# A hybrid gated-DeltaNet and attention block: two elementwise steps move from GpSimd to VectorE

## The chip, the cores and the metric

The kernel runs on one core of one Trainium2 chip. A core has TensorE (matmuls and transposes, PE in the profile), VectorE (DVE), ScalarE (ACT), GpSimd (POOL) and the DMA queues. The metric is the device time of one execution in microseconds (us). Three runs of the kernel before are known. Their median is compared with that of the changed kernel.

## The reference

One layer over 2048 tokens of width 1024. A normed input is projected; part of the columns go through a short causal convolution into a gated delta rule with four heads of width 128, part into a sliding-window attention with eight query heads; the joined outputs are projected and added to the input, and a squared-ReLU MLP follows.

```python
qkv = silu(causal_conv(concat([gq, gk, gv]), conv_w))
beta = sigmoid(gb); g = -exp(a_log) * softplus(ga + dt_bias)
# delta rule, a chunk of tokens at a time; gc = cumsum(g), decay[i, j] = exp(gc_i - gc_j)
a = where(strict, (k * beta) @ k.T * decay, 0)          # strictly lower triangular
lower = a + eye
u = solve(lower, v * beta); w = solve(lower, k * beta * exp(gc))
qk = (q @ k.T) * decay; q_dec = q * exp(gc)
v_new = u - w @ state; o = q_dec @ state + qk @ v_new
# attention over a window, ALiBi, a learned sink; then
x = x + concat([rmsnorm(o) * silu(z), o_attn]) @ w_out
x = x + square(relu(rmsnorm(x) @ w1)) @ w2
```

## The kernel before, in words

The 2048 tokens are four groups of 512 (a loop of the program, `g` = 0 to 3), and a group is four tiles of 128 tokens. In a group the program first runs the input projections in units of 24 matmuls (each float32 product as three products of a high and a low part), then the mixing stage, then the output projection and the MLP, again in units. ScalarE makes the high part of each unit's weights (`w_h`), VectorE the low part (`w_l`).

The mixing stage takes the four tiles in two passes, `q` = 0 and `q` = 1, with two tiles, `a` = 0 and `a` = 1, side by side. For the delta rule it inverts a triangular 128x128 matrix a head, by doubling. Its first factor `xi` is written by VectorE from `at` with a mask (`inverse_start`); then the identity `I` must be added to it. TensorE transposes the sum into the PSUM bank from which ScalarE copies `ti` (`p_t0`, L1248; the copy at L555). After that come six levels: TensorE multiplies `at` by `ti` (L1077, ps<-ti,at), VectorE masks the product into `d1` (L952), TensorE multiplies that by `xi` (ps<-d,xi), VectorE adds it to `ti` (L966), and TensorE transposes `ti` (L1280), which ScalarE copies to `xi` (L564). After the levels, q multiplied by its decay (`q_tile` times `eg`) meets the state in `state_and_out`.

The attention is threaded through the same stage in steps: a table names at which point of a pass step k stands, and each engine carries out its part of it. At step k TensorE makes the scores of pair k (`sc`), VectorE scales and masks them (`ss`, L875), finds maximum and its negative (L878, L880), ScalarE takes the exponentials, VectorE the reciprocal of the sum of pair k-1 (L887, L889), GpSimd scales the exponentials `pp` of pair k-1 (L320), and TensorE transposes `pp` of pair k-2 (`pt`, L1194) and multiplies those of pair k-3 by the values (`ov`). Pass q = 0 carries steps 0 to 9, pass q = 1 steps 10 to 18. Step 0 stands at the point "gram", step 1 at "query"; in q = 1 "before" has step 10, "gram" step 11 and "query" step 12.

Each engine's order is that in which its code is written; waits are on semaphores. `x0a` says that `xi` is masked, `x0` that the identity is in it, `qd_r` that q is decayed. In the q = 0 pass alone one weight unit is prepared inside the stage, at "query": ScalarE casts `w_h` after its exponentials of step 1, and VectorE's `w_l` (L656) stands in its queue ahead of the first mask of level 0 (L952).

Of the kernel before, what the change touches and what calls it, by code (L numbers as in the profile page):

```python
# [32 lines left out]
ALU = mybir.AluOpType  # L33
# [3 lines left out]
P = 128  # L37
# [58 lines left out]
def build(nc, x, w, par, con, bias, out):  # L96
    with ExitStack() as ctx:
        def sb(name, shape, dt=F32, scope=ctx):
            return scope.enter_context(nc.sbuf_tensor(name, shape, dt))

        def signal(name, per_group, credit=0, step=1):
            return Signal(ctx.enter_context(nc.semaphore(name)), per_group, credit, step)
# [16 lines left out]
        qkvz = sb("qkvz", [P, 16, TOK])  # L119
# [10 lines left out]
        eg = sb("eg", [P, 2, HEADS, P])  # L130
# [3 lines left out]
        xi = sb("xi", [P, 2, HEADS, P])  # L134
# [37 lines left out]
        def ring(a, k):  # L172

            return 4 + 2 * a + k % 2

        def heads(b):
            return ps[:, b, :].rearrange("p (h c) -> p h c", h=HEADS)

        I = cst[:, K_ID, :]
# [28 lines left out]
        def per_head(m):  # L208

            return m.unsqueeze(1).to_broadcast([P, HEADS, P])  # L210
# [35 lines left out]
        B = {n: signal(n, TILES) for n in  # L246
             ("p_gr p_br p_gg p_kt p_vt p_kq p_t0 p_wt p_vv p_oo p_su p_on "
              "dta_r d2 db_r at_r x0a x0 qk_r vb_r kb_r kd_r o1 o2 mlo "
              "eg_r dt_r t0 wtc vnc osq_r oln orr mhi qd_r").split()}
# [47 lines left out]
        @block.gpsimd  # L297
        def _(pool):
            def load_next(g):
                for i in range(XPARTS):  # L300
                    part = slice(i * (KT // XPARTS), (i + 1) * (KT // XPARTS))
                    pool.dma_start(x_next[:, part], x[g, :, part]).then_inc(next_loaded[i].sem, 16)

            load_next(0)

            pool.wait_ge(unit_done.sem, unit_done.after(0, 1))
            pool.dma_start(bia[:], bias.rearrange("p (v j e k) -> p v j e k", v=2, j=PAIRS, e=2)).then_inc(bias_loaded, 16)
            with pool.Fori(0, GROUPS) as g:

                pool.wait_ge(unit_done.sem, unit_done.after(g, 1))  # L310
                pool.nop(nofuse=True)
                pool.dma_start(xs[:], x[g]).then_inc(x_loaded.sem, 16)
                for q in range(TILES // 2):
                    def attend(stage):

                        for k in STEPS[q].get(stage, ()):
                            n = k - 1
                            if 0 <= n < TILES * PAIRS:
                                pool.wait_ge(A["rden"].sem, A["rden"].after(g, n + 1))
                                nc.gpsimd.tensor_tensor(pp[:, n % 2, :, HD:], pp[:, n % 2, :, HD:],  # L320
                                                        att[:, n % 2, RDEN].unsqueeze(2).to_broadcast([P, 2, KEYS]),
                                                        ALU.mult).then_inc(A["p_ready"].sem, 1)

                    def w(s, a):
                        pool.wait_ge(s.sem, s.after(g, 2 * q + a + 1))

                    attend("before")
                    for a in range(2):
                        w(B["x0a"], a)
                        nc.gpsimd.tensor_tensor(xi[:, a], xi[:, a], per_head(I), ALU.add).then_inc(B["x0"].sem, 1)  # L330
                    attend("gram")
                    attend("query")
                    for a in range(2):

                        q_tile = qkvz[:, 0:4, (2 * q + a) * P:(2 * q + a + 1) * P]
                        w(B["p_kq"], a)
                        nc.gpsimd.tensor_tensor(q_tile, q_tile, eg[:, a], ALU.mult).then_inc(B["qd_r"].sem, 1)  # L337
                    for l in range(LEVELS):
                        attend(f"level{l}")
                    attend("w")  # L340
                    attend("value")


                pool.wait_ge(unit_done.sem, unit_done.after(g, U_MLP + 32 + 16))
                pool.nop(nofuse=True)
                load_next((g + 1) % GROUPS)
                for m in range(KT):
                    pool.wait_ge(res.sem, res.after(g, 2 * KT + m + 1))
                    pool.nop(nofuse=True)
                    pool.dma_start(out[g, :, m], xs[:, m]).then_inc(y_stored.sem, 16)  # L350
                pool.wait_ge(y_stored.sem, y_stored.after(g, KT))
                pool.nop(nofuse=True)
            pool.wait_ge(x_loaded.sem, x_loaded.after(GROUPS, 0))
            for part in next_loaded:
                pool.wait_ge(part.sem, part.after(GROUPS, 1))
# [292 lines left out]
        def _(dve):  # L648
            def own(sig, g, n):

                dve.wait_ge(sig.sem, sig.after(g, n))
# [53 lines left out]
            with dve.Fori(0, GROUPS) as g:  # L705
# [116 lines left out]
                def wt(s, t):  # L822
                    dve.wait_ge(s.sem, s.after(g, t + 1))

                def decay(t):

                    a = t % 2
                    wt(B["p_gr"], t)
                    dve.tensor_tensor(d1[:, a], heads(ring(a, 0)), per_head(cst[:, K_CAUS, :]),
                                      ALU.add).then_inc(B["dta_r"].sem, 1)  # L830
                    dve.tensor_tensor(sm[:, t, DGC].unsqueeze(2), heads(ring(a, 0))[:, :, P - 1:P],
                                      sm[:, t, GC].unsqueeze(2), ALU.subtract).then_inc(B["d2"].sem, 1)
# [11 lines left out]
                def inverse_start(t):  # L844

                    a = t % 2
                    wt(B["at_r"], t)
                    if t == 0:

                        own(normed, g, NORMS + 1)  # L850
                    dve.tensor_tensor(xi[:, a], at_[:, a], per_head(cst[:, K_M0, :]), ALU.mult).then_inc(B["x0a"].sem, 1)

                decay(0)
                decay(1)
# [43 lines left out]
                for q in range(TILES // 2):  # L898
                    def attend(stage):
                        for k in STEPS[q].get(stage, ()):  # L900
                            if ends_tile(k) is not None and stage == "w":
                                att_out(ends_tile(k))
                            if k < TILES * PAIRS:
                                scores(k)
                            if 0 <= k - 1 < TILES * PAIRS:
                                softmax(k - 1)
# [16 lines left out]
                    for a in range(2):  # L923
                        w(B["p_kq"], a)
                        dve.tensor_tensor(qk[:, a], heads(ring(a, 1)), dt_[:, a], ALU.mult).then_inc(B["qk_r"].sem, 1)
                    attend("query")
                    if q == 0:
                        split_lo(g, U_BA, 8)
# [596 lines left out]
```

## Time and profile before

| | |
|---|---|
| median of 3 runs (lowest, highest) | 2788.9 us (2783.86, 2795.06) |
| the profiled execution: its time, its span | 2795.29 us, 2793.7 us |
| mean granted clock of TensorE, as a share of the full 2.4 GHz | 0.980 |
| TensorE busy | 2699.1 us, 97% |
| VectorE busy | 1469.7 us, 53% |
| ScalarE busy | 1008.0 us, 36% |
| GpSimd busy | 125.3 us, 4% |

The span is from the first to the last instruction of the profiled execution, and its time is 1.6 us more. Rows of a timeline have the start in us from the span's start, the length in us, the engine, the line of the program, the operation, and output<-inputs; "x2" is two in a row. The bracket at the end is the time for which the engine sat idle before it, and what ended that. The granted clock (PEclk) is the share of full speed that TensorE was given in a stretch: 1.00 is 2.4 GHz and 0.50 is 1.2 GHz.

### The profile page before, as it was taken

The page shows a single profiled execution, that of the slowest core. Times are in us where ns is not written, and L with a number is a line of the kernel's source. Part 1 is how long each engine was busy: PE and PEld are TensorE (multiplying, and loading weights), DVE is VectorE, ACT ScalarE, POOL GpSimd, SP SyncE. Part 2 cuts the span into 40 slices and gives each one's busy share as a digit, 9 for nine tenths or more (in the row PEclk, how much of TensorE's full clock was granted, in tenths as well). Part 3 has the DMA queues.
Part 4 walks back from the last instruction along what each step waited for, and adds up shares of the span by engine and source line. Part 5 has one row for each costly group of instructions (what it writes and reads, how often), then busy time and mean ns, then how long its engine had stood idle before and what let it go on. Part 6 is the DMA issues. An engine that isn't in the chain of part 4 may idle for free.

```text
span 2793.7 us, 38877 instructions
## 1 busy us (share of the span) xinstructions
PE 2699.1 (97%) x13726; PEld 2238.5 (80%) x13726; DVE 1469.7 (53%) x2205; ACT 1008.0 (36%) x1813; POOL 125.3 (4%) x157
## 2 busy tenths in 40 slices
PE   6999999999999999999999999999999999999998
PEld 4878878888878887888887887888888788788887
DVE  5566464364656546435465654634556555463454
ACT  4445332222453433222344453322234544322222
POOL 0011000000001100000000110000000011000000
PEclk9989999999997999999999899999999979999999
DMA  4210123234320012233332001232333200223232
GB/s 183 90 46 1 36 88 101 93 98 147 133 91 31 1 46 91 98 98 106 135 137 83 24 1 61 92 101 94 131 121 124 78 14 1 68 98 98 97 136 76
DMA packets 62027, 233.74 MB, mean 84 GB/s; under 512 B 7232, under 2 KB 7232, under 8 KB 61120
## 3 DMA queue, kind: packets, MB, share of 16 engines
q1 hardware_dynamic: 55728, 203.09, 22.1%
q0 software_dynamic: 6160, 28.84, 2.8%
q8 instruction: 82, 1.34, 0.2%
q14 instruction: 57, 0.47, 0.1%
HBM read 223.52 MB, written 8.39 MB: 83 GB/s over the span
## 4 chain that ended last, share of the span: by engine, by line
PE 71%; issue 24%; POOL 2%; DVE 1%; ACT 1%; POOLq 0%; DVEq 0%; ACTq 0%
PE ps L1077 69%; POOL pp L320 1%; PE ps L1280 1%; PE ps L1194 1%; POOL xi L330 0%; PE ps L1260 0%; ACT xi L564 0%; DVE h_l L1016 0%; POOL qkvz L337 0%; DVE acc L664 0%; DVE eg L985 0%; DVE eg L988 0%; ACT dt L581 0%; DVE h_l L994 0%; ACT dt L583 0%
## 5 line engine op out<-in xcount | busy, mean ns | idle before, releaser
L1077 PE MATMUL ps<-h_h,w_h 128*128 128x512 f32 x2016 | 796.9, 395 | 23.7 <-DVE h_l L1016 9.1
L1077 PE MATMUL ps<-h_h,w_l 128*128 128x512 f32 x2016 | 786.2, 390 | 0.0
L1077 PE MATMUL ps<-h_l,w_h 128*128 128x512 f32 x2016 | 785.7, 390 | 0.0
L656 DVE TENSOR_TENSOR w_l<-stage,w_h 128x1024 fp32r<-128x1024 f32 x385 | 475.6, 1235 | 337.8 <-ACT w_h L366 324.9
L366 ACT CAST w_h<-stage 128x1024 fp32r<-128x1024 f32 x385 | 402.2, 1045 | 551.8 <-PE ps L1077 543.2
L1077 PEld LDWEIGHTS ps<-h_h,w_h 128*128 128x128 f32 x2016 | 379.1, 188 | 123.4 <-DVE h_l L1016 12.5
L1077 PEld LDWEIGHTS ps<-h_l,w_h 128*128 128x128 f32 x2016 | 379.4, 188 | 80.6 <-issue 3.8
L1077 PEld LDWEIGHTS ps<-h_h,w_l 128*128 128x128 f32 x2016 | 379.1, 188 | 79.4
L1077 PE MATMUL ps<-ff_h,w_h 128*128 128x512 f32 x1024 | 400.0, 391 | 0.0
L1077 PE MATMUL ps<-ff_h,w_l 128*128 128x512 f32 x1024 | 398.4, 389 | 0.0
L1077 PE MATMUL ps<-ff_l,w_h 128*128 128x512 f32 x1024 | 398.4, 389 | 0.0
L621 ACT ACTIVATE ff_h<-fb 128x512 f32 (+1 forms) x128 | 81.1, 633 | 481.1 <-DVE fb L1030 481.1
L1077 PEld LDWEIGHTS ps<-ff_l,w_h 128*128 128x128 f32 x1024 | 192.2, 188 | 40.9 <-issue 1.0
L1077 PEld LDWEIGHTS ps<-ff_h,w_h 128*128 128x128 f32 x1024 | 192.2, 188 | 40.7 <-issue 1.0
L1077 PEld LDWEIGHTS ps<-ff_h,w_l 128*128 128x128 f32 x1024 | 192.2, 188 | 39.8
L1030 DVE SCALAR_TENSOR_TENSOR fb<-ps,rt 128x512 f32<-128x512 f32 x128 | 88.5, 691 | 230.2 <-PE ps L1077 220.6
L1049 DVE TENSOR_TENSOR xs<-ps,xs 128x512 f32 (+1 forms) x64 | 44.3, 692 | 187.9 <-PE ps L1077 187.9
L564 ACT COPY xi<-ps 128x512 f32<-128x512 f32 x96 | 52.1, 588 | 224.9 <-PE ps L1280 224.9
L1077 PE MATMUL ps<-d,xi 128*128 128x64 f32 x768 | 106.0, 297 | 11.1 <-DVE d L952 6.1
L1077 PEld LDWEIGHTS ps<-d,xi 128*128 128x128 f32 x768 | 101.0, 212 | 18.3 <-issue 8.8
L718 DVE SCALAR_TENSOR_TENSOR cy<-raw,prm,cy 128x512 f32<-128x512 f32 x144 | 107.9, 749 | 14.6 <-DVE cy L714 6.7
L1077 PE MATMUL ps<-ti,at 128*128 128x64 f32 x768 | 107.1, 300 | 2.8 <-ACT ti L555 2.8
(153 smaller groups left out, 2431.4 us busy)
## 6 DMA issues: line engine op xcount, KB each, us to landing
stage<-w SPq DMA_DIRECT2D x385, 512.0 KB, 3.3
x_next<-x POOLq DMA_DIRECT2D x20, 512.0 KB, 6.3
xs<-x POOLq DMA_DIRECT2D x4, 2048.0 KB, 8.8
out<-xs POOLq DMA_DIRECT2D x32, 256.0 KB, 2.3
bia<-bias POOLq DMA_DIRECT2D x1, 1536.0 KB, 7.5
cst<-con SPq DMA_DIRECT2D x1, 1152.0 KB, 5.5
prm<-par SPq DMA_DIRECT2D x1, 38.5 KB, 1.8
```

Of the source, the lines that this page charges most:

```text
L320: nc.gpsimd.tensor_tensor(pp[:, n % 2, :, HD:], pp[:, n % 2, :, HD:], att[:, n % 2, RDEN].unsqueeze(2).to_broadcast([P, 2, KEYS]), ALU.mul ...
L366: act.copy(w_h[:, b], stage[:, s]).then_inc(w_hi.sem, 1)
L564: act.copy(xi[:, a], heads(ring(a, 3 * l + 1))).then_inc(x_ready.sem, 1)
L621: act.activation(ff_h[:, i * 4 + s, :], fb[:, s % 2], ACT.Square).then_inc(fh_ready.sem, 1)
L656: dve.tensor_tensor(w_l[:, b], stage[:, s], w_h[:, b].bitcast(F32), ALU.subtract).then_inc(w_lo.sem, 1)
L718: dve.scalar_tensor_tensor(out=cy[:, s % 2], in0=raw[:, s % 2, j:j + TOK], scalar=convw(prm, m, j), in1=cy[:, s % 2], op0=ALU.mult, op1=AL ...
L1030: dve.scalar_tensor_tensor(out=fb[:, s % 2], in0=ps[:, s % 2, :], scalar=0.0, in1=rt[:], op0=ALU.max, op1=ALU.mult).then_inc(fb_ready.sem, 1)
L1049: dve.tensor_tensor(xs[:, m, :], ps[:, s // 2 % 2, :], xs[:, m, :], ALU.add).then_inc(res.sem, 1)
L1077: return pe.matmul(o, a, b, start=start, stop=stop)
L1194: last = pe.transpose(o[:, e, c], pp[:, n % 2, e, c * P:c * P + P], I)
L1280: four(heads(ring(a, 3 * l + 1)), lambda o, h: pe.transpose(o, ti[:, a, h], I), p_x)
```

## The change

The two steps that GpSimd did for the delta rule, the add of `I` to `xi` (one instruction a tile) and the product of q and its decay (one a tile), are issued by VectorE. GpSimd keeps the scaling of `pp` and its DMAs. The add now stands right behind the mask on VectorE, with a wait for it (`x0a`); the two products of a pass stand behind the two `qk` products, ahead of the attention step at "query". Semaphores, operands and buffers are the same.

```diff
                     attend("before")
-                    for a in range(2):
-                        w(B["x0a"], a)
-                        nc.gpsimd.tensor_tensor(xi[:, a], xi[:, a], per_head(I), ALU.add).then_inc(B["x0"].sem, 1)
                     attend("gram")
                     attend("query")
-                    for a in range(2):
-
-                        q_tile = qkvz[:, 0:4, (2 * q + a) * P:(2 * q + a + 1) * P]
-                        w(B["p_kq"], a)
-                        nc.gpsimd.tensor_tensor(q_tile, q_tile, eg[:, a], ALU.mult).then_inc(B["qd_r"].sem, 1)
                     for l in range(LEVELS):
...
                     dve.tensor_tensor(xi[:, a], at_[:, a], per_head(cst[:, K_M0, :]), ALU.mult).then_inc(B["x0a"].sem, 1)
+                    wt(B["x0a"], t)
+                    dve.tensor_tensor(xi[:, a], xi[:, a], per_head(I), ALU.add).then_inc(B["x0"].sem, 1)
...
                         dve.tensor_tensor(qk[:, a], heads(ring(a, 1)), dt_[:, a], ALU.mult).then_inc(B["qk_r"].sem, 1)
+                    for a in range(2):
+                        q_tile = qkvz[:, 0:4, (2 * q + a) * P:(2 * q + a + 1) * P]
+                        dve.tensor_tensor(q_tile, q_tile, eg[:, a], ALU.mult).then_inc(B["qd_r"].sem, 1)
                     attend("query")
```

VectorE's queue in the q = 0 pass before the change, from the masks of `xi` to the scores of step 1 (line numbers of the kernel before):

```order
L851 TENSOR_TENSOR xi<-at,cst 128x512 x2
L863 SCALAR_TENSOR_TENSOR sm<-sm 128x4x4
...
L875 SCALAR_TENSOR_TENSOR ss<-ps,bia 128x384
L878 TENSOR_REDUCE att<-ss 128x2
L880 SCALAR_TENSOR_TENSOR att<-att,nsink 128x2
L925 TENSOR_TENSOR qk<-ps,dt 128x512 x2
```

The same place in the changed kernel, where its line numbers are 9 to 11 lower:

```order
L840 TENSOR_TENSOR xi<-at,cst 128x512
L842 TENSOR_TENSOR xi<-xi,cst 128x512
L840 TENSOR_TENSOR xi<-at,cst 128x512
L842 TENSOR_TENSOR xi<-xi,cst 128x512
L854 SCALAR_TENSOR_TENSOR sm<-sm 128x4x4
...
L866 SCALAR_TENSOR_TENSOR ss<-ps,bia 128x384
L869 TENSOR_REDUCE att<-ss 128x2
L871 SCALAR_TENSOR_TENSOR att<-att,nsink 128x2
L916 TENSOR_TENSOR qk<-ps,dt 128x512 x2
L919 TENSOR_TENSOR qkvz<-qkvz,eg 128x4x128 x2
```

Two adds now stand ahead of the scores of step 0 (L875 before, L866 now), and two products ahead of those of step 1.

VectorE's queue in the q = 1 pass before the change, from the first inverse input to the reciprocal of step 11:

```order
L839 TENSOR_TENSOR d<-ps,dt 128x512
L842 TENSOR_TENSOR at<-ps,d 128x512
L851 TENSOR_TENSOR xi<-at,cst 128x512
L839 TENSOR_TENSOR d<-ps,dt 128x512
L842 TENSOR_TENSOR at<-ps,d 128x512
L851 TENSOR_TENSOR xi<-at,cst 128x512
...
L875 SCALAR_TENSOR_TENSOR ss<-ps,bia 128x384
L878 TENSOR_REDUCE att<-ss 128x2
L880 SCALAR_TENSOR_TENSOR att<-att,nsink 128x2
L887 TENSOR_TENSOR att<-att 128x2
L889 RECIPROCAL att<-att 128x2
L925 TENSOR_TENSOR qk<-ps,dt 128x512 x2
```

The same place in the changed kernel:

```order
L828 TENSOR_TENSOR d<-ps,dt 128x512
L831 TENSOR_TENSOR at<-ps,d 128x512
L840 TENSOR_TENSOR xi<-at,cst 128x512
L842 TENSOR_TENSOR xi<-xi,cst 128x512
L828 TENSOR_TENSOR d<-ps,dt 128x512
L831 TENSOR_TENSOR at<-ps,d 128x512
L840 TENSOR_TENSOR xi<-at,cst 128x512
L842 TENSOR_TENSOR xi<-xi,cst 128x512
...
L880 RECIPROCAL att<-att 128x2
L916 TENSOR_TENSOR qk<-ps,dt 128x512 x2
L919 TENSOR_TENSOR qkvz<-qkvz,eg 128x4x128 x2
```

Here two adds stand ahead of the scores of step 11 and of the reciprocal of step 11, and two products ahead of the scores of step 12.

## Rows read from the trace of the kernel before

**Rows 1.** The cores, and the busy line of the page.

```profile
core 0: 2793.7 us, clock 0.980
PE 2699.1 (97%) x13726; PEld 2238.5 (80%) x13726; DVE 1469.7 (53%) x2205; ACT 1008.0 (36%) x1813; POOL 125.3 (4%) x157
```

**Rows 2.** Waits of TensorE: for what, us in total, times, longest.

```profile
PE ps L1077 <- DVE ss L875: 10.2, 4, 2.5
PE ps L1077 <- DVE d L952: 6.1, 4, 2.8
```

**Rows 3.** Groups of GpSimd's instructions: busy us, mean ns, idle before.

```profile
L330 POOL TENSOR_TENSOR xi<-xi,cst 128x512 f32<-128x512 f32 x16 | 21.6, 1360 | 568.8 <-DVE xi L851 568.8
L337 POOL TENSOR_TENSOR qkvz<-qkvz,eg 128x512 f32<-128x512 f32 x16 | 20.0, 1270 | 0.0
```

**Rows 4.** Groups of VectorE's instructions, shapes apart.

```profile
L656 DVE TENSOR_TENSOR w_l<-stage,w_h 128x1024 fp32r<-128x1024 f32 x385 | 475.6, 1235 | 337.8 <-ACT w_h L366 324.9 <-issue 7.2
...
L988 DVE TENSOR_TENSOR eg<-eg,qkvz 128x512 f32<-128x512 f32 x16 | 11.1, 692 | 0.6
...
L863 DVE SCALAR_TENSOR_TENSOR sm<-sm 128x16 f32<-128x16 f32 x4 | 4.9, 1231 | 0.0
...
L820 DVE TENSOR_SCALAR sm<-sm 128x16 f32<-128x16 f32 x4 | 0.7, 175 | 0.1
```

**Rows 5.** Timeline of VectorE in group 1, pass q = 0.

```profile
865.02 1.29 DVE L851 TENSOR_TENSOR xi<-at,cst 128x512 f32<-128x512 f32 x2
866.23 1.23 DVE L863 SCALAR_TENSOR_TENSOR sm<-sm 128x16 f32<-128x16 f32 x1
867.39 0.55 DVE L875 SCALAR_TENSOR_TENSOR ss<-ps,bia 128x384 f32<-128x384 f32 x1
...
869.84 0.55 DVE L875 SCALAR_TENSOR_TENSOR ss<-ps,bia 128x384 f32<-128x384 f32 x1
...
873.52 2.36 DVE L656 TENSOR_TENSOR w_l<-stage,w_h 128x1024 fp32r<-128x1024 f32 x1 [2.09 <-ACT w_h L366]
875.81 0.74 DVE L952 TENSOR_TENSOR d<-ps,cst 128x256 f32<-128x256 f32 x2
```

**Rows 6.** Timeline of TensorE at the same place.

```profile
867.99 0.59 PE L1077 MATMUL ps<-kn,aq 64*128 64x192 f32 x4 [2.54 <-DVE ss L875]
...
876.27 3.68 PE L1077 MATMUL ps<-d,xi 128*128 128x64 f32 x16 [1.11 <-DVE d L952]
```

**Rows 7.** Timeline of ScalarE there: the cast of the stage's weight unit.

```profile
872.46 1.03 ACT L366 CAST w_h<-stage 128x1024 fp32r<-128x1024 f32 x1
```

**Rows 8.** Timeline of GpSimd there.

```profile
865.80 2.86 POOL L330 TENSOR_TENSOR xi<-xi,cst 128x512 f32<-128x512 f32 x2 [139.32 <-DVE xi L851]
...
872.30 2.50 POOL L337 TENSOR_TENSOR qkvz<-qkvz,eg 128x512 f32<-128x512 f32 x2
```

**Rows 9.** Timeline of VectorE in group 1, pass q = 1.

```profile
949.97 0.69 DVE L842 TENSOR_TENSOR at<-ps,d 128x512 f32<-128x512 f32 x1
950.70 0.69 DVE L851 TENSOR_TENSOR xi<-at,cst 128x512 f32<-128x512 f32 x1
951.31 0.68 DVE L839 TENSOR_TENSOR d<-ps,dt 128x512 f32<-128x512 f32 x1
...
954.91 0.17 DVE L889 RECIPROCAL att<-att 128x2 f32<-128x2 f32 x1
...
958.95 0.42 DVE L952 TENSOR_TENSOR d<-ps,cst 128x256 f32<-128x256 f32 x1 [1.17 <-PE ps L1077]
```

**Rows 10.** Timeline of TensorE in that pass.

```profile
956.04 0.66 PE L1194 MATMUL ps<-cst,pp 128*128 128x128 f32 x4 [0.77 <-POOL pp L320]
```

**Rows 11.** Stretches: length, busy time by engine (count), PEclk, DMA share, GB/s.

```profile
869.20:899.90 30.70, 28.85 (x137) 26.61 (x136) 13.46 (x31) 8.33 (x27) 4.94 (x5) 0.50 0.06 18
930.00:992.00 62.00, 58.44 (x506) 51.72 (x506) 37.66 (x93) 29.96 (x86) 11.61 (x12) 1.00 0.01 1
2323.30:2326.60 3.30, 3.29 (x15) 3.30 (x16) 3.09 (x8) 3.30 (x11) 0.82 (x1) 0.50 0.00 0
```

## What the change should do to the time

> **What bounds the kernel now.** I first read the busy shares: TensorE works for 97% of the span, and the mean granted clock is 0.980 [rows 1]. So the time is TensorE's queue. An edit on VectorE or GpSimd can change it in two ways: by making TensorE's waits longer or shorter, or by moving its clock. VectorE's 53% alone says nothing against giving it more work; one must see where it works.
>
> Then I read TensorE's waits, longest first. Two of them are in the q = 0 pass, once in each group: 10.2 us in all for `ss` (2.5 each) and 6.1 us for the first mask of level 0 (`d`, L952) [rows 2]. In the timelines of group 1 both are easy to find [rows 5 to 8]. TensorE is out of work at about 865.4 and waits 2.54 us until VectorE has made the scores of step 0, which start at 867.39; it then starts at 867.99 [rows 5, 6]. At that place VectorE has no pause: the masks of `xi` at 865.02, a small row of `sm` at 866.23, the scores at 867.39. The second wait ends when VectorE, having finished `w_l`, does the mask at 875.81 [rows 5]; TensorE follows at 876.27 [rows 6].
>
> In pass q = 1 the place to look at is TensorE's transposes of `pp`, at 956.04 after 0.77 us of idling for GpSimd's `pp` [rows 10]. That `pp` needs VectorE's reciprocal at 954.91 [rows 9]. From the inverse inputs to that reciprocal VectorE is again busy without a pause. So both passes enter the levels through a stretch in which VectorE is the engine waited for, and GpSimd's two steps, 41.6 us of its time [rows 3], lie beside it. Nowhere among TensorE's longest waits does L330 or L337 stand.
>
> **The price of one instruction.** VectorE has never done these two steps here. The nearest row is a product of two 128x512 float32 operands in SBUF, one of them a strided slice of `qkvz`: 692 ns [rows 4]. GpSimd's 1270 to 1360 ns [rows 3] is the far end. What counts in a row of instructions is start to start. A dependent one follows after 0.73 us (949.97 to 950.70), an independent one after 0.61 (950.70 to 951.31) [rows 9]. I take these, since shape and operands are the same. By them each add costs 0.73 where it depends on the mask just ahead, and each product 0.61.
>
> **What VectorE gets back.** The row of `sm` at 866.23 has 16 elements a partition and takes 1231 ns, in all four groups; a row of the same size (L820) takes 175 ns [rows 4]. It starts during the first of GpSimd's two adds (865.80 to 868.66 together) [rows 8]. In the same way `w_l` at 873.52 takes 2.36 us [rows 5], against 1235 ns on the mean [rows 4], while GpSimd multiplies q from 872.30 to 874.80 [rows 8]. Without GpSimd's work there I give VectorE back 1.06 us and 1.13 us. The Trainium skill ("SBUF — State Buffer", section "SBUF: two separate sides") says why: GpSimd and a VectorE instruction with two SBUF inputs share a pair of ports, as an exclusive lock, so that the later one waits for the whole of the other. The two long rows here agree. If these lengths were VectorE's own, nothing would come back, and the sum below would be 4 x 2.2 = 8.8 us higher; that is a bound I keep.
>
> **Pass q = 0.** Before the scores of step 0: the masks begin at 865.02. Two pairs of mask and add take 2 x (0.73 + 0.61) = 2.68, to 867.70; the row of `sm` then costs about 0.1, so the scores begin at 867.80 instead of 867.39, 0.4 later. The sum with the identity is ready before that, at 867.8, so `x0` isn't what TensorE waits for, as it isn't now. The products of q (1.22) stand ahead of the scores of step 1: 869.84 becomes 869.84 + 0.4 + 1.2 = 871.45 [rows 5]. Behind these come ScalarE's exponentials of step 1, and behind them in its queue the cast of the weight unit, from 872.46 [rows 7] to 874.06. `w_l` waits for the cast: from 873.52 to 875.12. But it then takes 1.13 less, and L952 begins at 875.81 + 1.60 - 1.13 = 876.28. TensorE's second wait ends 0.47 us later. The 0.4 of the first wait is inside this, not beside it: everything between runs through it. So **+0.47 us a group**.
>
> **Pass q = 1.** Two adds, 0.73 each, stand ahead of the reciprocal at 954.91: it moves to 956.37, GpSimd's `pp` and TensorE's transposes at 956.04 move with it, and behind these in TensorE's queue stand the transposes of `xi` and level 0. **+1.46 us a group.** The products of q come after that reciprocal. They push back the scores of step 12, which TensorE has long left behind, and take 1.22 us of VectorE where it idles 1.17 us before L952 at 958.95 [rows 9]. That idle time hides them but for 0.05, which I leave out. If they took GpSimd's 1.27 each, the cover would be short by 1.4 us, and L952 would be late.
>
> Straight sum: 4 x (0.47 + 1.46) = **+7.7 us**. Low bound: if another wait already covers the adds of q = 1, 4 x 0.47 = 1.9; high bound with GpSimd's prices for the products and no ports given back, 7.7 + 8.8 + 4 x 2.6 = 27.
>
> **The clock.** In group 1 TensorE's idling at 865.4 to 868.0 is followed by 30.7 us at a granted clock of 0.50, while the same pass q = 1 ran at 1.00 [rows 11]. In group 3 the clock was at 0.50 for 3.3 us at the start of pass q = 1 and came back at once [rows 11]. All half-speed time together is (1 - 0.980) x 2 x 2793.7 = 112 us [rows 1], and up to half of that is lost. The change makes the idling longer, most of all in q = 1: what was 0.77 us at 956.04 becomes 2.2, in two pieces (before step 12's scores, which wait for step 11's, and before the transposes). I assume that two of the four q = 1 passes get one short stretch like that of group 3. At 3.3 us of half speed, 1.7 us each: **+3.4 us**. Bounds: none, 0; or a long one in each pass like that of group 1, 4 x 15 = 60. I take a value near the short row because the levels of q = 1 follow at once with a full queue.
>
> Sum: 7.7 + 3.4 = +11 us. On the profiled execution (2795.3 us) that is 2806.4. This execution is above the highest of the three runs; their median is 6.4 us lower, and I read that as clock luck in q = 0. So the predicted median is 2788.9 + 11 = **2800 us**, +0.4%. A measurement of this kernel can tell about 0.5%, 14 us, from no change: under 2775 is faster, over 2803 slower.
>
> **Rivals.**
> - *The clock stays down in q = 1.* For it: the longer idle time is much like that of q = 0, where the clock fell in group 1 for 30.7 us. Against it: the transposes and a full queue follow. Two long stretches instead of two short ones give 2788.9 + 7.7 + 2 x 8 to 2 x 15, that is 2812 to 2826.
> - *The added work is hidden.* If the wait that really ends last in q = 1 is another one (the copy of `ti` by ScalarE, say) and q = 0 gains from the ports what it loses, the time stays at 2787 to 2793. Against it: the bracket at 956.04 names GpSimd's `pp`, and VectorE has no gap ahead of its reciprocal.
> - *Faster: the ports decide.* If the freed ports give VectorE more than the adds take, the scores of step 0 begin before 867.39; TensorE's wait of 2.54 us shrinks and the clock may not fall in q = 0. At stake is half of 112 us at most, so 2735 to 2775. The point from which it decides: two adds for less than the 1.06 us returned, 0.53 each; 0.67 on the mean is what the rows give. The skill's port rule, named above, is the mechanism that would carry this, and both long rows bear it out; what is missing is size.
> - *The change is not what it says:* nothing speaks for it, since the queue before and after shows the instructions.
>
> **How the numbers follow.** The forecast 0.52, with a spread of about 8 us from the clock (the three runs span 11): a quarter of it lies over 2803, the rest within. The clock staying down 0.20, nearly all slower. Hidden 0.20, no change. Faster 0.06. Some 0.02 for what I don't see. Slower: 0.13 + 0.18 + 0.01 = 0.32. Faster 0.07 with a stray part of the unseen. The same: 0.61. The range for 8 in 10 leaves out most of the faster case and the upper half of the clock's: 2786 to 2815.
>
> **What the profile after would show.** GpSimd's busy time falls by 42 us to about 84, and VectorE's rises by 32 x 0.69 = 22 less 4 x 2.2, to about 1483. The row of `sm` drops from 1231 to under 200 ns, and the stage's `w_l` from 2.36 to 1.24. TensorE's wait for `ss` in q = 0 grows from 2.5 to 2.9 each, that before the transposes of `pp` in q = 1 to some 2.2 in two pieces. The forecast is wrong if an add or a product takes 1 us or more, if `w_l` doesn't shorten, if TensorE's transposes in q = 1 don't move by 1.5, or if the granted clock in q = 1 shows stretches at 0.50 of more than a few us.

## The result, and the profile after

The changed kernel takes 2800.85 us in the median of 13 runs (2798.23 to 2813.05). The kernel before takes 2789.0 us in the runs beside it (2781.9 to 2795.06, 13 runs). By these medians the change costs 11.9 us. The ratio of the two sets of runs, in which the high ones weigh too, is 1.0054, with a 95% interval of 1.004 to 1.0068; that is some 15 us. So the changed kernel is slower, by about half a per cent.

First the cores and the busy line of the page, to be held against [rows 1]. The profiled execution took 2812.61 us, at the upper end of the runs.

```profile
core 0: 2811.0 us, clock 0.975
...
PE 2712.5 (96%) x13726; PEld 2251.5 (80%) x13726; DVE 1481.5 (53%) x2237; ACT 1009.2 (36%) x1813; POOL 84.1 (3%) x125
```

GpSimd has lost 41.2 us and VectorE has gained 11.8 us. VectorE gains less than the steps take there, as the groups of instructions show (busy us, mean ns of one, idle before).

```profile
L645 DVE TENSOR_TENSOR w_l<-stage,w_h 128x1024 fp32r<-128x1024 f32 x385 | 471.4, 1224 | 337.5 <-ACT w_h L355 324.7 <-issue 7.0
L842 DVE TENSOR_TENSOR xi<-xi,cst 128x512 f32<-128x512 f32 x16 | 11.1, 692 | 0.5
L919 DVE TENSOR_TENSOR qkvz<-qkvz,eg 128x512 f32<-128x512 f32 x16 | 10.3, 681 | 0.0
L854 DVE SCALAR_TENSOR_TENSOR sm<-sm 128x16 f32<-128x16 f32 x4 | 0.7, 167 | 0.0
```

The adds and products take 21.4 us. The row of `sm` falls from 1231 to 167 ns, and all `w_l` together from 475.6 to 471.4 us [rows 4]. So the port came free, as the forecast had it.

TensorE's waits (for what, us in total, times, longest) moved as follows.

```profile
PE ps L1071 <- DVE ss L866: 15.1, 8, 2.9
PE ps L1071 <- DVE h_l L1010: 8.4, 5, 2.0
PE ps L1071 <- DVE d L946: 4.6, 4, 1.2
PE ps L1188 <- POOL pp L320: 3.1, 4, 0.8
```

The wait for `ss` was 10.2 us in four pieces [rows 2]. It now comes eight times: four of 2.9 in pass q = 0, and four new ones in q = 1, 1.26 us in groups 1 and 3, 0.49 and 0.36 in groups 0 and 2. The timeline of VectorE in group 1, pass q = 0, answers to [rows 5] (start, length, line, in brackets the idle time before).

```profile
872.08 0.69 DVE L840 TENSOR_TENSOR xi<-at,cst 128x512 f32<-128x512 f32 x1
872.80 0.69 DVE L842 TENSOR_TENSOR xi<-xi,cst 128x512 f32<-128x512 f32 x1
873.41 0.68 DVE L840 TENSOR_TENSOR xi<-at,cst 128x512 f32<-128x512 f32 x1
874.13 0.69 DVE L842 TENSOR_TENSOR xi<-xi,cst 128x512 f32<-128x512 f32 x1
874.74 0.17 DVE L854 SCALAR_TENSOR_TENSOR sm<-sm 128x16 f32<-128x16 f32 x1
874.83 0.55 DVE L866 SCALAR_TENSOR_TENSOR ss<-ps,bia 128x384 f32<-128x384 f32 x1
...
877.27 1.28 DVE L919 TENSOR_TENSOR qkvz<-qkvz,eg 128x512 f32<-128x512 f32 x2
878.48 0.55 DVE L866 SCALAR_TENSOR_TENSOR ss<-ps,bia 128x384 f32<-128x384 f32 x1
...
882.17 1.23 DVE L645 TENSOR_TENSOR w_l<-stage,w_h 128x1024 fp32r<-128x1024 f32 x1 [2.09 <-ACT w_h L355]
883.31 0.75 DVE L946 TENSOR_TENSOR d<-ps,cst 128x256 f32<-128x256 f32 x2
...
953.42 0.69 DVE L840 TENSOR_TENSOR xi<-at,cst 128x512 f32<-128x512 f32 x1
954.15 0.69 DVE L842 TENSOR_TENSOR xi<-xi,cst 128x512 f32<-128x512 f32 x1
...
956.93 0.69 DVE L842 TENSOR_TENSOR xi<-xi,cst 128x512 f32<-128x512 f32 x1
...
958.97 0.17 DVE L880 RECIPROCAL att<-att 128x2 f32<-128x2 f32 x1
...
960.24 1.28 DVE L919 TENSOR_TENSOR qkvz<-qkvz,eg 128x512 f32<-128x512 f32 x2
```

Count from the first mask of `xi`. The scores of step 0 started 2.37 us after it (865.02 to 867.39) and now start 2.75 after it. The first mask of level 0 (`d`) moves from 10.79 to 11.23. The last five rows are pass q = 1: the reciprocal follows the mask by 5.55 us, where it was 4.21 (950.70 to 954.91, [rows 9]). TensorE, in the next rows, shows that it is this that reaches the bound engine.

```profile
875.43 0.59 PE L1071 MATMUL ps<-kn,aq 64*128 64x192 f32 x4 [2.92 <-DVE ss L866]
...
883.78 3.67 PE L1071 MATMUL ps<-d,xi 128*128 128x64 f32 x16 [1.18 <-DVE d L946]
...
958.14 0.60 PE L1071 MATMUL ps<-kn,aq 64*128 64x192 f32 x4 [1.26 <-DVE ss L866]
...
960.10 0.66 PE L1188 MATMUL ps<-cst,pp 128*128 128x128 f32 x4 [0.77 <-POOL pp L320]
...
1644.88 0.59 PE L1071 MATMUL ps<-kn,aq 64*128 64x192 f32 x4 [0.36 <-DVE ss L866]
```

TensorE's first product with `d` starts 11.70 us after the mask, where it was 11.25 [rows 5, 6]: +0.45. Its transposes of `pp` start 6.68 us after the mask of pass q = 1, where it was 5.34 [rows 9, 10]: +1.34. The 0.77 us of idling for GpSimd's `pp` is unchanged. What is new stands ahead of it, 1.26 us for the scores of step 11. The last row is the same place in group 2.

The stretches of the granted clock answer to [rows 11] (length, busy time by engine, PEclk, DMA share, GB/s). The first two are in the q = 0 passes of groups 0 and 1, then comes a pass q = 1 at full speed, then two stretches in q = 1 of groups 2 and 3, and one at the start of the MLP.

```profile
183.70:214.20 30.50, 28.33 (x135) 26.49 (x135) 13.10 (x33) 8.08 (x25) 2.47 (x3) 0.50 0.05 18
...
876.60:896.90 20.30, 18.58 (x86) 17.22 (x85) 10.36 (x24) 7.10 (x24) 1.65 (x2) 0.50 0.08 26
930.00:996.00 66.00, 61.19 (x533) 54.10 (x528) 41.41 (x102) 32.17 (x93) 7.44 (x9) 1.00 0.01 1
...
1637.80:1641.00 3.20, 3.20 (x17) 2.88 (x15) 3.03 (x8) 3.20 (x12) 0.83 (x1) 0.50 0.00 0
...
2340.90:2357.80 16.90, 16.90 (x82) 16.68 (x80) 6.66 (x17) 4.08 (x11) 0.82 (x1) 0.50 0.00 1
374.80:378.00 3.20, 3.20 (x9) 2.44 (x9) 3.20 (x6) 3.20 (x6) 0.00 (x0) 0.50 0.00 0
```

To see where the time lies, I cut each profiled execution at marks of VectorE's timeline: the first mask of `xi` of a group's pass q = 0, that of its pass q = 1, the first `h_l` (the low part of the MLP's input), and the next group's first mask. The table gives the sums over the four groups, in us; what stands ahead of the first mask (178.4 to 180.5 in all kernels) is left out.

| kernel | pass q = 0 | pass q = 1 | rest |
|---|---|---|---|
| before | 332.7 | 426.7 | 1854.2 |
| after | 334.5 | 439.7 | 1858.2 |
| e1_add_only | 319.3 | 434.5 | 1855.9 |
| e2_mul_only | 321.4 | 426.7 | 1854.6 |
| e3_behind | 327.8 | 427.8 | 1854.1 |
| e9_mixed | 322.1 | 426.9 | 1853.9 |
| e4_fill_q1 | 345.0 | 432.1 | 1858.1 |
| e5_fill_before | 296.7 | 426.8 | 1854.4 |
| e7_fill_after | 304.3 | 432.1 | 1858.6 |
| e10_mixed_fill | 295.4 | 426.8 | 1855.9 |
| e12_fill_before_mlp | 299.5 | 426.8 | 1855.2 |
| e11_fill_after_mlp | 301.2 | 432.3 | 1854.6 |
| e13_mixed_fill_mlp | 295.5 | 427.5 | 1855.0 |

One pass q = 0 of before or after takes either 80.4 to 81.4 or 85.7 to 86.3 us, by when the clock comes back; that may make most of the spread of the runs, which have no trace but for the profiled one. One pass q = 1 took 106.68 before. After the change it takes 108.03, 108.01, 108.02, and in group 3, with 16.9 us at half speed, 115.66.

### The profile page after: what moved, and what is told of

It is laid out like the page before. It is cut to its first block, busy times and chain, and to the rows that moved or that the text cites. A ratio compares the mean times of both kernels' runs of the same rounds, so it can differ in the third digit from the quotient of the medians.

```text
span 2811.0 us, 38861 instructions
## 1 busy us (share of the span) xinstructions
PE 2712.5 (96%) x13726; PEld 2251.5 (80%) x13726; DVE 1481.5 (53%) x2237; ACT 1009.2 (36%) x1813; POOL 84.1 (3%) x125
## 3 DMA queue, kind: packets, MB, share of 16 engines
q8 instruction: 82, 1.34, 0.2%
## 4 chain that ended last, share of the span: by engine, by line
PE 64%; issue 33%; POOL 1%; ACT 1%; DVE 1%; POOLq 0%; DVEq 0%
PE ps L1071 62%; POOL pp L320 1%; PE ps L1274 1%; PE ps L1188 1%; PE ps L1254 0%; ACT xi L553 0%; DVE h_l L1010 0%; DVE acc L653 0%; DVE eg L979 0%; PE ps L1242 0%; DVE h_l L988 0%; DVE eg L982 0%; ACT dt L570 0%; ACT dt L572 0%; ACT h_h L577 0%
## 5 line engine op out<-in xcount | busy, mean ns | idle before, releaser
L645 DVE TENSOR_TENSOR w_l<-stage,w_h 128x1024 fp32r<-128x1024 f32 x385 | 471.4, 1224 | 337.5 <-ACT w_h L355 324.7
L1071 PEld LDWEIGHTS ps<-d,xi 128*128 128x128 f32 x768 | 103.6, 217 | 16.9 <-issue 8.8
```

The lines of the kernel that those rows point to most:

```text
L645: dve.tensor_tensor(w_l[:, b], stage[:, s], w_h[:, b].bitcast(F32), ALU.subtract).then_inc(w_lo.sem, 1)
L1071: return pe.matmul(o, a, b, start=start, stop=stop)
```

## The experiments

The runs come in two sets: variants of the change, and the same kernels with filler matmuls in TensorE's waits, so that the change is seen with the clock up. The fillers multiply constants into a PSUM bank where the next real matmul overwrites the result; nothing reads it, and the output stays as it is. Beside e1 to e4 the kernel before took 2789.25 us in the median, beside e5 to e10 2789.24, and beside e11 to e13 2789.6.

**e1_add_only: the adds alone.** GpSimd keeps the products.

```diff
-                        nc.gpsimd.tensor_tensor(xi[:, a], xi[:, a], per_head(I), ALU.add).then_inc(B["x0"].sem, 1)
...
+                    dve.tensor_tensor(xi[:, a], xi[:, a], per_head(I), ALU.add).then_inc(B["x0"].sem, 1)
```

> Only the two adds of the identity move to VectorE, the products of q stay on GpSimd. Queue theory (what counts is what stands ahead of the scores in VectorE's queue): the first mask of level 0 comes 0.4 us later in each q = 0 pass, because w_l still collides with GpSimd's products; the reciprocal of step 11 comes 1.34 us later in each q = 1 pass; 4 x 1.75 = +7 us, and a few us of clock: ratio to the kernel before 1.003 to 1.005. Load theory (any work added to VectorE costs by its length): half of the whole change's 11.8 us, ratio 1.002.

Measured: 2798.75 us (2789.72 to 2805.99, 6 runs), ratio 1.0039 [1.0025, 1.0052]. The adds carry most of the cost, all of pass q = 1 among it (TensorE's first product with `d` is again 1.34 us later in groups 0 and 1; in the other two a stretch at half speed adds to it). In pass q = 0 the groups differ by more than a microsecond, which nothing foretold. VectorE's `w_l` in group 0 and in group 1:

```profile
187.53 2.14 DVE L653 TENSOR_TENSOR w_l<-stage,w_h 128x1024 fp32r<-128x1024 f32 x1 [2.31 <-ACT w_h L363]
...
874.65 1.23 DVE L653 TENSOR_TENSOR w_l<-stage,w_h 128x1024 fp32r<-128x1024 f32 x1 [2.09 <-ACT w_h L363]
```

and GpSimd's two products beside them:

```profile
186.10 2.49 POOL L334 TENSOR_TENSOR qkvz<-qkvz,eg 128x512 f32<-128x512 f32 x2
...
873.44 3.56 POOL L334 TENSOR_TENSOR qkvz<-qkvz,eg 128x512 f32<-128x512 f32 x2
```

In group 0 `w_l` waits for the second product; in group 1 it gets in between the two, runs at its full pace, and the second product waits for it. The first product with `d` comes 11.63 us after the mask in groups 0 and 2, and 10.50 in groups 1 and 3, where it was 11.25. The ports that the forecast gave back were therefore a matter of which instruction stands first.

**e2_mul_only: the products alone.** The second half of the change's diff, without the first.

```diff
-                        nc.gpsimd.tensor_tensor(q_tile, q_tile, eg[:, a], ALU.mult).then_inc(B["qd_r"].sem, 1)
...
+                        dve.tensor_tensor(q_tile, q_tile, eg[:, a], ALU.mult).then_inc(B["qd_r"].sem, 1)
```

> Only the two products of q move to VectorE, the adds stay on GpSimd. Queue theory: in q = 0 the scores of step 1 come 1.2 us later but w_l takes 1.13 us less, so the first mask of level 0 moves by about 0.1 us; in q = 1 the products lie in VectorE's idle time of 1.17 us before the mask of level 0: nothing. Ratio 0.999 to 1.001. Load theory: half of 11.8 us, ratio 1.002.

Measured: 2789.61 us (2782.77 to 2793.72, 11 runs), ratio 1.0001 [0.9992, 1.001]. Pass q = 1 is the same to 0.01 us (426.7 in the table), and the first product with `d` in q = 0 comes 0.07 later. The products cost nothing: in q = 0 the shorter `w_l` pays for them, in q = 1 VectorE's idle time does. That VectorE's mere load costs time is refuted.

**e3_behind: both steps on VectorE, behind what TensorE waits for.** The adds stand behind the scores, maximum and reciprocal of the step at "gram"; the products stand in levels 4 and 5.

```diff
                     for a in range(2):
+                        w(B["x0a"], a)
+                        dve.tensor_tensor(xi[:, a], xi[:, a], per_head(I), ALU.add).then_inc(B["x0"].sem, 1)
+                    for a in range(2):
                         w(B["p_kq"], a)
...
+                        else:
+                            a = l - 4
+                            q_tile = qkvz[:, 0:4, (2 * q + a) * P:(2 * q + a + 1) * P]
+                            dve.tensor_tensor(q_tile, q_tile, eg[:, a], ALU.mult).then_inc(B["qd_r"].sem, 1)
```

> All four instructions a pass on VectorE, as in the change, at other places: the adds behind the scores of step 0 (q = 0) or step 11 and the reciprocal (q = 1), the products of q in levels 4 and 5. Queue theory: nothing stands ahead of the scores, and GpSimd no longer holds the ports, so the first wait of q = 0 ends about 1 us earlier and the first mask of level 0 about 0.9 us earlier; q = 1 unchanged: -3.6 us, ratio 0.998 to 0.9995. Load theory: as slow as the change, ratio 1.004 to 1.005.

Measured: 2790.08 us (2779.86 to 2796.57, 12 runs), ratio 0.9992 [0.998, 1.0004]. The place, not the engine, made the cost. In q = 0 the first product with `d` comes 1.0 us sooner than before the change, 10.25 after the mask in all groups; the gain that this should make, some 3 us, is too small to be told from nothing by the totals. In q = 1 it comes 0.25 later, for a reason that three rows of group 1 show, one of VectorE, one of GpSimd, one of TensorE.

```profile
947.77 1.90 DVE L914 TENSOR_TENSOR xi<-xi,cst 128x512 f32<-128x512 f32 x2
```

```profile
947.93 1.19 POOL L320 TENSOR_TENSOR pp<-pp,att 128x384 f32<-128x384 f32 x1 [4.81 <-DVE att L878]
```

```profile
949.18 0.66 PE L1190 MATMUL ps<-cst,pp 128*128 128x128 f32 x4 [1.02 <-POOL pp L320]
```

GpSimd's `pp` comes while VectorE's first add runs and takes 1.19 us instead of 0.83; VectorE's two adds together take 1.90 instead of 1.28. TensorE waits for `pp` 1.02 us instead of 0.77. That is the same lock as in e1, the other way round. The rule in the Trainium skill ("SBUF — State Buffer", section "SBUF: two separate sides") is that whichever starts first keeps the pair of ports for its whole instruction; the rows of e1 and e3 agree in both directions.

**e9_mixed: e3, but the adds of pass q = 1 stay on GpSimd.**

```diff
+                    for a in range(2 if q else 0):
+                        pool.wait_ge(B["x0a"].sem, B["x0a"].after(g, 2 * q + a + 1))
+                        nc.gpsimd.tensor_tensor(xi[:, a], xi[:, a], per_head(I), ALU.add).then_inc(B["x0"].sem, 1)
                     attend("gram")
-                    for a in range(2):
+                    for a in range(0 if q else 2):
                         w(B["x0a"], a)
```

> In q = 0 the adds on VectorE behind the scores of step 0, in q = 1 the adds on GpSimd as before, the products of q on VectorE in levels 4 and 5. Queue theory: q = 0 gains 1.0 us a group up to the first product with xi, q = 1 as before (9.4 us from the mask to that product, without the 0.25 that GpSimd's pp lost to the adds in the run with all four behind): -4 us, ratio 0.9980 to 0.9990. If the gain in q = 0 is eaten by the clock: 1.000.

Measured: 2784.75 us (2780.62 to 2790.69, 12 runs), ratio 0.9988 [0.9977, 0.9999]. Pass q = 0 has its 10.25, pass q = 1 its old length. By the trace this should beat the kernel before by 4 x 1.0 us. The medians differ by 4.5 us, and the interval, 0.3 to 6.4 us, contains the 4; from e3 the total can't be told. The Trainium skill ("Perfetto Trace Analysis", section "Optimizing GPSIMD Operations") advises to prefer other engines where possible. Here the trace decides place by place. In q = 0 e9 does so and gains; in q = 1 GpSimd's two adds, 1.28 and 1.27 us in group 1, lie beside TensorE's work, and VectorE's, 0.69 us each in the changed kernel, lie ahead of it.

**e4_fill_q1: the changed kernel with fillers in pass q = 1.** 512 columns ahead of the scores of step 12 and 256 behind the products that follow them.

```diff
+                            if q and stage == "query":
+                                pe.wait_ge(A["ptc"].sem, A["ptc"].after(g, k - 2))
+                                fill(512)
...
+                            if q and stage == "query":
+                                fill(256)
```

> The changed kernel with two extra matmuls in each q = 1 pass (one of 512 and one of 256 columns, into a PSUM bank that is free there, their results never read), set where TensorE would idle for the scores of step 11 and for pp. If the part of the loss above 4 x 1.8 = 7.2 us is the clock in pass q = 1: the granted clock stays at 1.00 there, the wide spread of the changed kernel's runs goes, and the ratio is 1.0025 to 1.003. If that part has another cause: 1.004 to 1.0055.

Measured: 2800.52 us (2798.93 to 2817.02, 6 runs), ratio 1.004 [1.0027, 1.0053]. The ratio is one that the expectation gave to another cause, and the wide spread stayed. The parts say why: no pass q = 1 had a long stretch at half speed, and the four took 108.01 to 108.05 us, yet all four groups had a stretch at half speed at the start of the MLP, as three of the changed kernel's had (1858.1 in the column "rest", 3.9 over before). These 3.9, the 5.4 of pass q = 1 and 4 x 0.45 of pass q = 0 make 11.1, and the medians differ by 11.3. So 1.34 a group is there without the long stretch, and the 7.6 us of group 3 in the profile after come with it. That the fillers keep it away isn't shown: in e1, which has none, no pass q = 1 had a long one either. The profiled execution is the slowest of the six; in it all four q = 0 passes had the long stretch (345.0).

**e5_fill_before and e7_fill_after: fillers in pass q = 0, and in both passes.** The kernel before, and the changed one with those of e4 too, get fillers where TensorE waits for `ss` and for the first `d`.

```diff
+                    if q == 0:
+                        pe.wait_ge(nln_done.sem, nln_done.after(g, NORMS))
+                        fill(512)
+                        fill(512)
+                        fill(256)
...
+                    if q == 0:
+                        fill(256)
...
+                        if l == 0 and q == 0:
+                            fill(512)
+                            fill(512)
+                            fill(512)
```

> The kernel before with extra matmuls in each q = 0 pass (results never read, a PSUM bank that is free there), set where TensorE would idle: 512+512+256 columns ahead of the scores of step 1, 256 behind the transposes of xi, 3 x 512 ahead of the first product with xi. Clock theory: TensorE's idling is what takes the clock down in q = 0; filled, the granted clock stays at 1.00, some 100 us at half speed go, and the time falls by 30 to 45 us: 2744 to 2759, ratio 0.984 to 0.989, with little spread. If the clock falls for another reason: 2789 or a little more, ratio 1.000 to 1.002.

> The changed kernel with the same extra matmuls in q = 0 and those of the run before in q = 1. With the clock out of it, what is left against the filled kernel before is the straight sum: queue theory 4 x (0.45 + 1.35) = +7 us, so 2751 to 2766 where the filled kernel before is at 2744 to 2759. If the queue shifts were worth less than the segments show (later waits giving them back): the two filled kernels within 3 us of each other.

Measured: e5 2760.1 us (2758.14 to 2763.34, 4 runs), ratio 0.99 [0.9885, 0.9916]; e7 2771.71 us (2770.88 to 2775.37, 6 runs), ratio 0.9938 [0.9926, 0.995]. The stretch of e5 in which the kernel before had 0.50:

```profile
855.00:900.00 45.00, 43.39 (x351) 36.80 (x351) 29.75 (x70) 17.69 (x56) 11.36 (x10) 1.00 0.04 13
```

With the waits filled the clock stays at 1.00 in all four q = 0 passes (two short stretches at 0.50 are left, each at the start of a pass q = 1), and they take 296.7 instead of 332.7 us. The clock theory holds, though e5 lies 1 us above its forecast. Not all of the gain is the clock: in three of the four groups `w_l` escaped GpSimd's products, as in two of e1, and the first product with `d` came at 10.47 instead of 11.25, some 2.3 us in all. In e7 three q = 0 passes took 75.3 us; that of group 2 had 6.8 us at half speed in spite of the fillers and took 78.4.

Between e5 and e7 lie 11.6 us, as between the kernels without fillers, where 7 was forecast; e7 is 5.7 us above its range. About 4 of the 11.6 are not VectorE's. All four groups of e7 have a stretch like this one, just behind a wait of TensorE at the start of the MLP; the stretch, then the row ahead of it:

```profile
1045.60:1048.80 3.20, 3.20 (x9) 2.52 (x8) 3.20 (x6) 3.20 (x6) 0.00 (x0) 0.50 0.00 0
```

```profile
1044.97 0.50 PE L1071 MATMUL ps<-h_h,w_h 128*128 128x512 f32 x1 [2.04 <-DVE h_l L1010]
```

**e10_mixed_fill: e9 with the fillers of pass q = 0** (512, 256 and three times 512 columns, at the places of e5, but the 256 stand ahead of the transposes of `xi` and not behind them).

```diff
+                    if q == 0:
+                        pe.wait_ge(nln_done.sem, nln_done.after(g, NORMS))
+                        fill(512)
...
+                    if q == 0:
+                        fill(256)
...
+                        if l == 0 and q == 0:
+                            fill(512)
+                            fill(512)
+                            fill(512)
```

> The same with extra matmuls in q = 0 at TensorE's shorter waits (512, 256, and 3 x 512 columns). If both theories hold it is the fastest: 4 us under the filled kernel before, 2740 to 2755, ratio 0.982 to 0.988. If the extra matmuls themselves delay the chain at the new places: not under the filled kernel before.

Measured: 2759.44 us (2758.28 to 2761.37, 4 runs), ratio 0.9896 [0.9882, 0.9911]: 4 us above its forecast, and not to be told from e5. The fillers don't delay it, the rival of the expectation: the first product with `d` comes at 10.25 as in e9. But two of its four groups had the stretch at the start of the MLP, none of e5's, and in three of e5's `w_l` had escaped GpSimd's products.

**e11, e12, e13: fillers at the start of the MLP too.** e7, e5 and e10 each get two matmuls of 512 columns in the wait for `h_l`.

```diff
+                for _ in range(2):
+                    mm(ps[:, PT, :], I, cst[:, 0:4, :].rearrange("p n c -> p (n c)"))
                 pe.wait_ge(res.sem, res.after(g, KT - 1))
```

> The kernel before with filler matmuls in the waits of the first pass (as in e5_fill_before, 2760.1 us), and two more of 512 columns where TensorE waits for h_l at the start of the MLP. No group of e5_fill_before had a half-speed stretch there, so there is nothing to remove. Theory A (the half-speed stretches at the start of the MLP follow TensorE's wait for h_l and cost about 1 us each where they occur): 2758 to 2761 us, ratio about 0.990, same as e5_fill_before. Theory B (the stretches there have nothing to do with that wait): the same here, 2758 to 2761 us. This run is the base for the next.

> The changed kernel with filler matmuls in the waits of both passes (as in e7_fill_after, 2771.7 us), and two more of 512 columns where TensorE waits 2.0 us for h_l at the start of the MLP. Theory A (the four half-speed stretches of 3.4 us there follow that wait and cost about 1 us each): they go, 2766 to 2769 us, ratio 0.992 to 0.993, and what is left over e12_fill_before_mlp is 7 to 9 us, 4 x (0.45 + 1.33) = 7.1 for the later work on VectorE and up to 4 x 0.8 for the port, where GpSimd's products yield to w_l in the kernel before. Theory B (the stretches there come from elsewhere): they stay, 2771 to 2772 us, ratio 0.994.

> The mixed version (first pass: add and products on VectorE behind the work that TensorE waits for; second pass: adds on GpSimd as before) with filler matmuls in the first pass (as in e10_mixed_fill, 2759.4 us, which had half-speed stretches at the start of the MLP in two of four groups), and two more of 512 columns at that place. Theory A: the two stretches go, 2755 to 2758 us, ratio 0.988 to 0.989, some 2 to 4 us under e12_fill_before_mlp. Theory B: they stay, 2759 to 2760 us, the same as e12_fill_before_mlp.

Measured, all three on one chip: e12 2762.36 us (2760.17 to 2763.2, 5 runs), ratio 0.9901 [0.9887, 0.9915]; e11 2768.97 us (2767.74 to 2769.83, 6 runs), ratio 0.9925 [0.9913, 0.9937]; e13 2757.95 us (2756.91 to 2759.86, 4 runs), ratio 0.9885 [0.9869, 0.9901]. The place in e11, stretch and wait:

```profile
1045.60:1048.80 3.20, 2.96 (x12) 2.00 (x13) 3.20 (x6) 3.20 (x6) 0.00 (x0) 1.00 0.00 0
```

```profile
1045.50 0.50 PE L1071 MATMUL ps<-h_h,w_h 128*128 128x512 f32 x1 [0.33 <-DVE h_l L1010]
```

The four stretches are gone (1854.6 in the table against 1858.6), so they followed TensorE's wait. The run e12 came out 1.4 us over its forecast at the median; its fillers have nothing to save there, and in its profile `w_l` lost the race in all four groups (299.5 in pass q = 0 against e5's 296.7). And e11 against e12 is the change with the clock up: at 1.00 in every q = 0 pass and at the start of the MLP, with one short stretch at the start of a pass q = 1 in e11 and two in e12, and these three passes are at most 0.07 us longer than the others. It is +6.6 us by the medians, a little under the 7 to 9 expected. In the profiled pair pass q = 0 takes +1.7 and pass q = 1 +5.5, together +7.2. The third, e13, beats both kernels, by 1.15% against the kernel before. It lies 4.4 us under e12, the ranges apart: the gain of e9 holds with the clock up. Of it 4.0 us are pass q = 0; in one pass q = 1 a short stretch at half speed cost 0.7.

## Why the prediction was right, and which term was off

**The straight sum held.** It was +7.7 us; with the clock up, e11 against e12, it is 6.6 by medians and 7.2 by the cut trace. Its terms:

- *The price of one instruction:* 692 and 681 ns, start to start 0.72 and 0.61 (872.08, 872.80, 873.41). As read from the nearest row.
- *What VectorE gets back:* `sm` 167 ns and the stage's `w_l` 1.23 us, as forecast. The forecast didn't see that `w_l`'s loss is a race: in e1 two groups of four escaped it with the products still on GpSimd, and in e5 three of four. Where the kernel before wins the race, the change costs 0.8 us a group more.
- *Pass q = 0:* +0.47 a group forecast, +0.45 measured.
- *Pass q = 1:* +1.46 forecast, +1.34 measured. Most of the difference is one term left out. In the kernel before the negative maximum ran beside GpSimd's second add (from 953.52) and took 0.27 us; with no add there it takes 0.16, and that 0.11 comes off. The wait did come in two pieces, 1.26 and 0.77 in group 1. The rows of the negative maximum, first of the kernel before, then of the changed one:

```profile
954.53 0.27 DVE L880 SCALAR_TENSOR_TENSOR att<-att,nsink 128x2 f32<-128x2 f32 x1
```

```profile
958.71 0.16 DVE L871 SCALAR_TENSOR_TENSOR att<-att,nsink 128x2 f32<-128x2 f32 x1
```

- *The products in q = 1:* hidden, as forecast; e2 shows it alone.

**The clock term had the right sign and roughly the right size, and the wrong place.** This is the step that failed: "two of the four q = 1 passes get one short stretch like that of group 3", at "1.7 us each". Two passes did get one, and they cost nothing: 108.03 and 108.02 us against 108.01 without. TensorE was busy in them, but behind them it waits for VectorE in any case, and that wait for `ss` shrank from 1.26 us to 0.49 and 0.36. The kernel before shows the same in the very stretch that the price was taken from: with it the pass q = 1 of group 3 took 106.67 us, the other three 106.66 to 106.68. What the clock cost in the profiled execution was one long stretch in group 3's pass q = 1 (7.6 us), and 1.0 to 1.3 us at the start of the MLP in three groups (3.6 of the +4.0 in the column "rest"), a place that the forecast didn't name. By the medians the clock's share is, as a difference, 11.9 less 6.6, some 5 us (by the ratio, 15 less 6.6, some 8), where 3.4 was forecast. That the predicted median, 2800, lies within 1 us of the measured one is therefore in part luck. In e1 two short stretches came a little later in pass q = 1, behind the wait, and cost 1.24 us each (109.25 against 108.01): the price forecast was near, where such a stretch meets work.

**The rivals.** *Hidden:* no. Pass q = 1 is longer by 1.3 us or more in every group of every kernel with the adds ahead of the reciprocal, and the ratio excludes 1. *The clock stays down in q = 1:* it did in one pass of four in the profile, which makes 2812.61 us a high run. Six of the 13 runs are at 2804.5 or above, and their mean granted clock is 0.975 to 0.978, that of the other seven 0.978 to 0.980. The three at 2812.5 or above all have 0.975; where in the kernel the clock was down is known of the profiled one alone. *The ports decide:* the point named was right, the adds cost more than came back. The stake was real too, since e5 gained 29 us, most of it from a full clock in q = 0. A shorter wait didn't collect it: in e3 and e9 TensorE's wait for `ss` is 1.48 us instead of 2.54, and all eight q = 0 passes still had 13.7 us or more at half speed. Matmuls in the waits did.

**The forecast's own signs of being wrong.** Two of them need an answer. TensorE's transposes in q = 1 moved by 1.34 us, not 1.5, and the 0.11 above makes most of that. And the granted clock in q = 1 did show a stretch at 0.50 of more than a few us, 16.9 in group 3: by the forecast's own terms this speaks against its clock term, and the clock rival came true in that one pass.

**What stays open.** In before, e2, e3, e5 and e9 none of 20 groups had a stretch at half speed at the start of the MLP; in after, e1, e4 and e7 13 of 16 had, and in e10 two of four. TensorE waits 2.04 us for `h_l` there in the kernel before as well. With the wait filled, in e11 and e13, none of eight groups had one; what besides the wait brings it on wasn't found. Which of the runs without a profile had a long stretch in pass q = 1 is open too.

## What to carry to other kernels

An operation that is off the path of the bound engine is best left on a slow engine that has time; moving it to a fast one costs its length wherever that engine's queue is waited for, less what the slow engine had held up, so look at what stands behind it and not at the busy share. When it must move, put it behind the instruction that the bound engine waits for: e3 took back the whole loss that way, and so did e9, which leaves the adds of q = 1 on GpSimd. And before reckoning what a stretch at half clock costs, ask whether the bound engine waits for another one soon behind it: then the time was lost already.

## What the runs showed of the hardware

- GpSimd and VectorE hold each other off in both directions, for whole instructions: `w_l` 2.36 us instead of 1.23 beside GpSimd's product, the product pair 3.56 instead of 2.5 us where `w_l` got in between, `pp` 1.19 instead of 0.83 beside VectorE's add. A row of 16 elements a partition took 1231 instead of 167 ns. Not every instruction is held off: the scores of step 0, with one input in PSUM, take 0.55 us beside GpSimd's second add [rows 5, 8] and 0.55 without it (874.83). Which of the two waits is a race: with the same code `w_l` lost it in two groups of e1 and won it in two.
- A handful of matmuls whose results nobody reads, put into TensorE's waits at the start of pass q = 0, kept the granted clock at 1.00 there in 23 of the 24 passes of six kernels and made the kernel before 1.0% faster (2789.24 to 2760.1 us). The waits lay just ahead of the 13.7 to 30.7 us at 0.50 in every q = 0 pass of the kernel before; during most of such a stretch TensorE was busy, 28.85 of 30.70 us [rows 11].
- A stretch of 3.4 us at 0.50 shortly ahead of a wait of TensorE cost nothing (passes of 106.67 and 108.02 us with it, 106.68 and 108.01 without); the same length behind that wait cost 1.24 us.
- Two more such matmuls kept it at 1.00 at the start of the MLP, where a 2.04 us wait had been followed by 3.4 us at 0.50.
